# Expert weights w_gate and w_up read in another row order, with the gathered features permuted

## The edit

The loads of w_gate and w_up put feature row 8p + k on partition p, chunk k, where row 128k + p was before. One partition's eight rows are now neighbours in memory. The order of the target in SBUF is unchanged: chunk k of gate and chunk k of up alternate, 1 KB each. To match, chunk k of the gathered features is made of the features k, k + 8, k + 16 and so on: the weights operand of the gather's matmuls is read with a step of eight elements.

```diff
             def load_gu(e, s, signal):
                 for j, w in enumerate((w_g, w_u)):
-                    sp.dma_start(egu[s][:, :, j, :], row(w, e).rearrange("a (k p) c -> p (a k) c", p=P)).then_inc(signal, 16)
+                    sp.dma_start(egu[s][:, :, j, :], row(w, e).rearrange("a (p k) c -> p (a k) c", p=P)).then_inc(signal, 16)
...
                     def mms(bk):
                         for i in range(3):
                             for q, part in enumerate((hn_hi, hn_lo)):
-                                last = pe.matmul(bk[:, 0:T], part[:, i, k * P:k * P + P], gsel[:, i, j * T:j * T + T],
+                                last = pe.matmul(bk[:, 0:T], part[:, i, k:D:KD], gsel[:, i, j * T:j * T + T],
                                                  start=(i == 0 and q == 0), stop=(i == 2 and q == 1))
```

## What the kernel has to compute

```python
def hierarchical_moe(h, w_rg, b_rg, w_re, b_re, w_gate, w_up, w_down):
    ...
    out = jnp.zeros_like(hf)
    for e in range(N_EXPERTS):
        he = jax.nn.silu(hf @ w_gate[e]) * (hf @ w_up[e])
        out = out + combine[:, e:e + 1] * (he @ w_down[e])
    return out.reshape(shp)
```

## Where the time went without the edit

| what | value |
|---|---|
| time, median of 3 | 906.3 us (901.84 to 906.77) |
| span of the profiled execution | 905.0 us |
| PE busy | 821.2 us (91%) |
| PEld busy (weight loads, beside PE) | 646.6 us (71%) |
| DVE busy | 383.7 us (42%) |
| ACT busy | 272.4 us (30%) |
| bytes moved, mean | 176.75 MB, 195 GB/s |
| packets, of them under 2 KB | 133456, 117171 |

### Its profile

The page is one execution under the profiler, slowest core; times in us unless marked ns, Lnnn a source line. Parts: engine busy times, 40 slices in busy tenths (PEclk is TensorE's granted clock), DMA queues, the critical chain, the costliest instruction groups (busy, mean ns, idle before and its releaser), DMA issues.

```text
span 905.0 us, 12721 instructions
## 1 busy us (share of the span) xinstructions
PE 821.2 (91%) x5000; PEld 646.6 (71%) x5000; DVE 383.7 (42%) x742; ACT 272.4 (30%) x509; POOL 79.9 (9%) x101
## 2 busy tenths in 40 slices
PE   5899999999989999999999959998888888887995
PEld 3789799798689699899998847654444445454873
DVE  3659233644473354694456468211111111112433
ACT  5445341221121142533443333231121221213332
POOL 3000120210300120100000150000000000000211
PEclk9999999999799699999999979999998998998997
DMA  9443422553432452445544095799999999997001
GB/s 285 111 139 94 121 77 87 204 157 93 173 93 73 152 186 79 168 143 145 171 151 140 1 322 178 248 368 363 369 367 364 369 365 367 369 364 299 1 1 58
DMA packets 133456, 176.75 MB, mean 195 GB/s; under 512 B 6227, under 2 KB 117171, under 8 KB 133412
## 3 DMA queue, kind: packets, MB, share of 16 engines
q1 hardware_dynamic: 127956, 155.99, 53.2%
q0 software_dynamic: 5456, 20.15, 6.2%
HBM read 165.15 MB, written 10.97 MB: 195 GB/s over the span
## 4 chain that ended last, share of the span: by engine, by line
PE 65%; SPq 11%; DVE 9%; DMA 9%; ACT 4%; issue 2%; POOL 0%; DVEq 0%; ACTq 0%
PE bank L557 9%; PE bank L558 9%; PE bank L559 9%; DMA egu<-in_w_up_dram 8%; SPq L487 6%; PE bank L853 6%; SPq L484 5%; PE bank L963 4%; PE bank L691 3%; PE bank L706 3%; PE bank L864 2%; ACT w_hi L1014 2%; DVE w_lo L1426 2%; PE bank L824 2%; PE bank L650 2%
## 5 line engine op out<-in xcount | busy, mean ns | idle before, releaser
L853 PE MATMUL bank<-egu,xb 128*64 128x256 f32 x1024 | 138.7, 429 | 35.1 <-DMA egu<-in_w_up_dram 31.9
L1426 DVE TENSOR_TENSOR w_lo<-wring,w_hi 128x1024 fp32r<-128x1024 f32 x84 | 102.6, 1225 | 132.1 <-ACT w_hi L1014 131.8
L557 PE MATMUL bank<-h_hi,w_hi 128*128 128x320 f32 x448 | 140.3, 313 | 10.3 <-DVE w_lo L1426 5.4
L1014 ACT ACTIVATE w_hi<-wring 128x1024 fp32r<-128x1024 f32 x84 | 88.5, 1057 | 192.6 <-PE bank L559 187.7
L853 PEld LDWEIGHTS bank<-egu,xb 128*64 128x64 f32 x1024 | 89.1, 154 | 75.7 <-issue 26.1
L558 PE MATMUL bank<-h_lo,w_hi 128*128 128x320 f32 x448 | 140.8, 314 | 0.0
L559 PE MATMUL bank<-h_hi,w_lo 128*128 128x320 f32 x448 | 139.6, 311 | 0.0
L557 PEld LDWEIGHTS bank<-h_hi,w_hi 128*128 128x128 f32 x448 | 85.9, 192 | 14.2 <-issue 7.4
L558 PEld LDWEIGHTS bank<-h_lo,w_hi 128*128 128x128 f32 x448 | 85.7, 191 | 0.1
L559 PEld LDWEIGHTS bank<-h_hi,w_lo 128*128 128x128 f32 x448 | 85.7, 191 | 0.0
L1814 DVE TENSOR_TENSOR sg<-sg,bank 128x128 f32<-128x128 f32 x32 | 9.2, 288 | 134.6 <-ACT sg L1189 134.6
(11 more groups left out here) (390 smaller groups left out, 1316.7 us busy)
## 6 DMA issues: line engine op xcount, KB each, us to landing
wring<-in_w_in_dram SPq DMA_DIRECT2D x32, 1024.0 KB, 5.6
egu<-in_w_gate_dram SPq DMA_DIRECT2D x32, 1024.0 KB, 11.2
egu<-in_w_up_dram SPq DMA_DIRECT2D x32, 1024.0 KB, 13.6
ed<-in_w_down_dram SPq DMA_DIRECT2D x32, 1024.0 KB, 12.4
cbuf<-in_state_mlstm_C_dram POOLq DMA_DIRECT2D x4, 2048.0 KB, 8.6
out_dram<-cbuf POOLq DMA_DIRECT2D x4, 2048.0 KB, 7.7
wring<-in_w_sout_dram SPq DMA_DIRECT2D x4, 1024.0 KB, 5.2
wring<-in_w_a_dram SPq DMA_DIRECT2D x4, 1024.0 KB, 5.2
```

The lines of the kernel that those rows point to most:

```text
L557: pe.matmul(bk[:, 0:T], w[:, k, 0, :], hi[:, k, 0:T], start=(k == 0), stop=False)
L853: last = pe.matmul(b_gu[s][j * CAP:(j + 1) * CAP, 0:FE], xb[:, s, k, :], egu[s][:, k, :, j * P:(j + 1) * P], start=(k == 0), stop=(k == KD ...
L1014: last = act.activation(hi[:, :, c, :], w[:, :, c * P:c * P + P], ACT.Copy)
L1426: last = dve.tensor_tensor(lo[:, :, a], w[:, :, a], hi[:, :, c, :].bitcast(F32), ALU.subtract)
```

## Timing with the edit

Slower: a run takes 1.2% more time than it did.

The kernel became slower: 915.29 us (median of 4 runs, 913.04 to 920.68) against 906.37 us, a ratio of 1.0121 with a 95% interval of 1.0076 to 1.0166, so between 7 and 15 us. The profiled execution spans 914.0 us, that of before 905.0 us.

The account below looks back on a forecast made before the run. The prediction took the DMA engines as the bound, full at 365 GB/s between 640 and 660 us, with TensorE waiting. Loads save nothing and the gather adds 1 us: 906.3 + 1 = 907 us, range 887 to 912.

Parts of the forecast that it names:

- packets would stay at 1 KB: Loads of w_gate and w_up: target stays eight 1 KB pieces, so rate stays and nothing is saved; held the likeliest case.
- a longer gather would move the whole stream of loads: Both gather halves stand ahead of the second expert's product, before which loads have only partly restarted; no separate size.
- the gather's term: Gather's weights read with a step of eight: nothing to 60 ns for each of 96, 0 to 6 us, taken as 1.
- a slower weight read to be hidden in part behind the matmul: In the gather, weight load (188 ns) and matmul are pipelined, about 147 ns per matmul; part of any slowdown is hidden.
- The strongest way to the other side: Gate and up loads at 394 GB/s: 18 us saved, less 1 for gather, 889 us; faster by over 0.5% had 0.36.

## Review

### Why the prediction was wrong

The prediction was 907 us, in a range of 887 to 912, with a chance of 0.22 for a kernel slower by over 0.5%; 915.29 us were measured, 1.2% more than before. The main cause of the measured outcome is the weight read of the gather with a step of eight float32. A weight load of 128 columns took 338 ns instead of 188, and the two halves of the gather together 23.5 us instead of 14.2. With the gather's step alone, and the old loads, the kernel took 914.98 us, a ratio of 1.0096 (1.0062 to 1.0131); with the new loads alone it took 905.44 us against 906.99.

- The prediction said that packets would stay at 1 KB because the target has gaps, and that the loads would save nothing. This held: 133456 packets before and after. It was shown from both sides, since a gapless target alone changed nothing either (907.05 us against 906.35), and both sides together took the packets to 76112 and the time to 887.51 us.
- It said that a longer gather would move the whole stream of loads, because both halves stand ahead of the second expert's product. This held: the product started 10.9 us later, the first load behind it was issued 10.9 us later, and the reduction behind the last expert 10.5 us later.
- The step that failed is the size of the gather's term. The prediction put the price of the stepped read at "between nothing and 60 ns for each of 96" and took 1 us in all, because it held a slower weight read to be hidden in part behind the matmul; the 60 ns were worked out from no row. The load grew by 150 ns, and only about 50 of them were hidden: a half of 48 matmuls went from 6.98 to 11.60 us, from 145 to 242 ns each, 97 ns more. That is 9.4 us for both halves, over the top of the estimate, which was 6. Under the plain read the matmuls were 145 ns apart while a load lasted 188, so consecutive loads already overlapped by 43 ns; with the step the overlap grew to 338 - 242 = 96 ns and no further. What limits the overlap was not tried.
- A second term was not in the sum: after a stepped half one expert's product ran at a lower granted clock and took 5.36 us instead of 3.67, 1.7 us more.
- The strongest way to the other side was that reading and writing are cut separately, so that w_gate and w_up go at w_down's 394 GB/s and 18 us are saved. They are not: with the new source rows alone packets and rate stayed. Where the packets do become long, with a gapless target as well, the rate was 418 GB/s and the kernel 27.8 us faster than the change, so 18 us was also too small a price.

With the measured terms the sum is 906.4 + 9.4 + 1.7 = 917.5 us, less the 1.5 us by which the reduction behind the experts was quicker in the profiled execution: 916 us, where 915.29 was measured.

### What to carry to other kernels

Before joining rows on one side of a DMA, look at the other side, and see in the count of packets whether anything was joined. Here the packets fell from 133456 to 76112, and the time with them, only when source and target were both one run. And a permutation that seems free, because it stands in an operand's access pattern, can have a price: with float32 weights a step of two cost nothing, and a step of four or more about 0.09 us for each matmul of 128 x 320, on a stretch of TensorE's work that everything behind it waited for.

### What the runs showed of the hardware beyond that

TensorE's granted clock fell in a product behind the stepped gather. These windows of the kernel after (from:to, length, busy times, then the granted clock, the DMA share and GB/s) are the first half of the gather and the product behind it:

```profile
549.86:561.46 11.60, 11.59 (x49) 11.36 (x47) 5.50 (x19) 3.50 (x8) 0.00 (x0) 1.00 0.23 90
562.60:567.96 5.36, 5.36 (x33) 3.70 (x33) 5.11 (x8) 0.83 (x2) 0.00 (x0) 0.68 0.01 3
```

TensorE counts as busy throughout the gather at full clock, but it starts a matmul only every 242 ns; then the clock of the product is 0.68 in the mean, so part of it ran at 1.2 and part at 2.4 GHz. The product of gate and up that takes 3.67 us took 5.36 once in each of the four profiled executions with a stepped gather, at the first expert or at the second, and at neither of the two in the four with the plain gather. What sets off the fall was not tried by itself.

The same eight executions split in the same way at the far end. The reduction behind the experts took 12.00 us at a granted clock of 1.00 in all four with a stepped gather, and 13.53 or 13.54 us at 0.87 in all four with the plain one, so 1.5 us of the loss came back there. Why the two go together is not shown.

With the long packets the clock of the experts' stage rose as well. The windows of 620 to 800 us, of the change and then with both sides as one run:

```profile
620.00:800.00 180.00, 152.92 (x960) 83.78 (x958) 27.80 (x87) 33.58 (x88) 0.00 (x0) 0.91 1.08 366
```

```profile
620.00:800.00 180.00, 158.08 (x1112) 86.02 (x1107) 31.62 (x98) 37.79 (x99) 0.00 (x0) 1.00 1.02 417
```

TensorE stood idle for 22 us of the 180 instead of 27, and its granted clock was 1.00 in the mean instead of 0.91. Whether the clock brought any time of its own was not tried; the DMA engines were still full there (a share of 1.02), at 417 GB/s.
